# Modulation of FFN1 made tile by tile, with FFN1's first two chunks following each tile of h

## What was changed

The eight weight blocks of FFN1's modulation now hold one tile each of shift and scale, for all inputs. For each tile `ada_parts` makes products in four column groups of 32, ScalarE copies them (`read_parts`), `ada_sum` adds the four groups, and VectorE adds bias and gain (`mod_tile`). The queue holds three of the blocks, x in four pieces, chunks 0 and 1, then the other five blocks and chunk 2. The norm's factor no longer waits behind modulation products. h is made in tiles with two rotating buffers, both sequences' columns in each tile; chunks 0 and 1 both pass over a tile once it is made, and the modulation tiles 3 to 7 stand between these passes. The high split of chunk 1 now comes after two tiles and that of chunk 2 after all eight, the low split of chunk 0 stands ahead of tile 3, and chunk 2 gets a high buffer of its own. Small products whose results are not used (`keep_clock`) stand in the start. `ada_share` gives no products of the other vectors to chunk 0.

```diff
-    room = up + [DT - 2] * DT + up + [DT - 2 if m <= ADA_LAST else 0 for m in range(DT)]
+    room = [0] + up[1:] + [DT - 2] * DT + up + [DT - 2 if m <= ADA_LAST else 0 for m in range(DT)]
...
+            for i in range(FIRST):
+                load_ada_pe(i)
+            xs = a["x"].rearrange("p (t n) -> p t n", t=DT)
             for i in range(4):
-                load_ada_pe(i)
-            sp.dma_start(x[:], a["x"].rearrange("p (t n) -> p t n", t=DT)).then_inc(x_in, 16)
-            sp.dma_start(x_g[:], a["x_g"].rearrange("p (t n) -> p t n", t=DT)).then_inc(x_in, 16)
-            for i in range(4, 2 * ADA_BLOCKS):
-                load_ada_pe(i)
+                sp.dma_start(x[:, 2 * i:2 * i + 2], xs[:, 2 * i:2 * i + 2]).then_inc(x_in[i], 16)
             load_chunk(0)
             load_chunk(1)
+            for i in range(FIRST, DT):
+                load_ada_pe(i)
+            load_chunk(2)
             sp.dma_start(c_row[:], a["c"].rearrange("p (c k) -> p c k", c=NC_)).then_inc(c_in, 16)
-            load_chunk(2)
...
+            def read_parts(t):
+
+                act.wait_ge(part_done, t + 1)
+                if t >= 2:
+                    act.wait_ge(mod_done, t - 1)
+                copy(quads[t % 2], pn[:, t % 2, 0:2 * P]).then_inc(part_read, 1)
...
             norm_root(1, slice(0, 4))
...
             split_hi(0)
-            read_mod_rows(3)
-            act.wait_ge(shift_ready, 1)
             hi_tile(0)
-            hi_group(0)
-            for t in range(1, DT):
+            hi_tile(1)
+            split_hi(1)
+            hi_tile(2)
+            for t in range(FIRST, DT):
+                read_parts(t)
                 hi_tile(t)
-            split_hi(1)
+            split_hi(2)
...
+            def mod_tile(t):
+
+                dve.wait_ge(mod_done, t + 1)
+                to = mod[:, 0:2 * DT].rearrange("p (s t) c -> p s t c", s=2)[:, :, t]
+                bias = prmv("bias")[:, 0:2 * DT].rearrange("p (s t) -> p s t", s=2)[:, :, t].unsqueeze(2).broadcast_to([P, 2, NC_])
+                tt(to, pn[:, t % 2, 2 * P:2 * P + 2 * NC_].rearrange("p (s c) -> p s c", s=2), bias, ALU.add).then_inc(mod_read, 1)
+                dve.wait_ge(mod_read, t + 1)
+                st.step(v.tensor_scalar(mod[:, SC1 + t], mod[:, SC1 + t], 1.0, prmv("gain")[:, t:t + 1], ALU.add, ALU.mult))
...
-            for t in range(DT):
-                scale_tile(t)
...
+            scale_tile(0)
+            scale_tile(1)
+            lo_tile(0)
+            scale_tile(2)
+            lo_tile(1)
+            split_lo(0)
+            for t in range(FIRST, DT):
+                mod_tile(t)
+                scale_tile(t)
+                lo_tile(t - 1)
+            lo_tile(DT - 1)
+            st.step(v.tensor_copy(x_g[:], x[:, :, 0:GB]))
...
-            split_lo(0)
+            for c in range(1, EARLY):
+                split_lo(c)
...
+            def early(t, *chunks):
+
+                for part, made in enumerate((h_hi_ready, h_lo_ready)):
+                    pe.wait_ge(made, t + 1)
+                    for c in chunks:
+                        if part == 0 and t == 0:
+                            pe.wait_ge(hi_ready, c + 1)
                         for s in range(2):
-                            mm(bank(s), up_w(s)(whi[0], t), hl[:, t, part], start=(t == 0 and part == 0), stop=False)
...
+                            mm(bank(2 * c + s), up_w(s)(high(c), t), hl[:, t, part], start=(t == 0 and part == 0), stop=False)
...
+            def ada_parts(t):
+
+                pe.wait_ge(ada_pe_in[t], 16)
+                if t >= 2:
+                    pe.wait_ge(mod_read, t - 1)
+                for k in range(DT):
+                    j = k % 4
+                    ins = mm(pn[32 * j:32 * j + 32, t % 2, 0:2 * P], cs[:, k], ada_pe[t][:, 2 * P * k:2 * P * (k + 1)], start=(k < 4), stop=(k >= 4),
+                             tile_position=(0, 32 * j))
+                ins.then_inc(part_done, 1)
+
+            def ada_sum(t):
+                pe.wait_ge(part_read, t + 1)
+                for s in range(2):
+                    at = 2 * P + NC_ * s
+                    ins = mm(pn[:, t % 2, at:at + NC_], quads[t % 2][:, P * s:P * (s + 1)], prmv("sum"), start=True, stop=True)
+                ins.then_inc(mod_done, 1)
+
+            def keep_clock(n):
+
+                for _ in range(n):
+                    mm(acc[0][:, 0, 0:P], ident, ident, start=True, stop=True)
...
+            keep_clock(16)
+            for t in range(FIRST):
+                ada_parts(t)
+                keep_clock(4)
+                ada_sum(t)
+            for m in range(DT):
+                pe.wait_ge(sq_ready, m + 1)
+                keep_clock(6)
             mean_square(1, range(4))
...
+            keep_clock(4)
             spread_factor(1, range(4))
...
+            keep_clock(12)
+            early(0, 0)
+            early(1, 0)
+            early(0, 1)
+            early(1, 1)
+            for t in range(FIRST, DT):
+                ada_parts(t)
+                early_lo(0, t - FIRST)
+                ada_sum(t)
+                early(t - 1, 0, 1)
+            early_lo(0, *range(DT - FIRST, DT - 1))
+            early_lo(1, 0, 1)
+            early(DT - 1, 0, 1)
+            early_lo(0, DT - 1)
+            early_lo(1, *range(2, DT))
```

More of the change, by code:

```diff
@@ L48 @@
 UNITS = 2 * HT + DT
-ADA_PE = list(range(SC1, SC1 + DT)) + list(range(SH1, SH1 + DT))
-ADA_BLOCKS = len(ADA_PE) // 4
+ADA_PE = list(range(SH1, SH1 + DT)) + list(range(SC1, SC1 + DT))
+PIPED, EARLY = 2, 3
+FIRST = 3
 ADA_DVE = [m for m in range(MOD_TILES) if m not in ADA_PE]
@@ L72 @@
 PRM, PRM_N = layout(("ident", P), ("mean", P), ("steps", P), ("bias", MOD_TILES), ("gain", 4 * DT), ("skip", CT),
-                    ("lam", 3 * NT), ("c", DT * NC_))
+                    ("lam", 3 * NT), ("c", DT * NC_), ("sum", NC_))
 RK = 4 * HEADS * HD
@@ L128, in build @@
         h_g = sb("h_g", [P, DT, GB])
+        ada_pe0, c_pad = overlay([("ada_pe0", [P, SLOT], F32), ("c_pad", [P, DT, 32], F32)])
         cst = sb("cst", [P, CST_N])
@@ L138, in build @@
         hid_o, = overlay([("hid_o", [P, FT, 2, OS], F32R)])
+        ada_pe_et = overlay([(f"ada_pe{i}", [P, SLOT], F32) for i in (1, 2)])
         et = sb("et", [P, 2, NT, P])
@@ L191, in build @@
         sq, ssq = tmp, h32[0]
+        nts = (h32[1], tmp[0])
+        quads = [tmp[1][:, 2 * P * s:2 * P * (s + 1)] for s in range(2)]
         nt_ring = h32[1]
-        ada_pe = overlay([(f"ada_pe{i}", [P, SLOT], F32) for i in range(4)]) + late_slots
-        _, nt = overlay([("ada_pe_", [P, 2, SLOT], F32), ("nt", [P, DT, TOK], F32)])
+        ada_pe = [ada_pe0] + ada_pe_et + overlay([(f"ada_pe{i}", [P, SLOT], F32) for i in range(3, DT)])
         ut, kt, vt, u4, prod, rot = overlay([("ut", [P, 4, 512], F32), ("kt", [P, 4, 512], F32), ("vt", [P, 4, 512], F32),
@@ L211, in build @@
         hid = sb("hid", [P, HT, 2, TOK], F32R)
-        whi_late = [whi_c, whi[1], whi[0], whi_v]
+        whi_late = [whi_c, whi[0], whi[1], whi_v]
         whi_out = whi_late[0:3] + [whi_out3]
-        fam = et[:].rearrange("p r t n -> p (r t n)")
         sig = sig_
@@ L243, in build @@
         xo = x[:, :, 0:OS]
-        prm_in, c_in, x_in, lc_in, cst_in, bb_in, s0_in = (sem(n) for n in ("prm_in", "c_in", "x_in", "lc_in", "cst_in", "bb_in", "s0_in"))
+        prm_in, c_in, lc_in, cst_in, bb_in, s0_in = (sem(n) for n in ("prm_in", "c_in", "lc_in", "cst_in", "bb_in", "s0_in"))
+        x_in = [sem(f"x_in{i}") for i in range(4)]
         raw_in = [sem(f"raw_in{s}") for s in range(10)]
-        ada_in, ada_pe_in = [sem(f"ada_in{s}") for s in range(2)], [sem(f"ada_pe_in{i}") for i in range(2 * ADA_BLOCKS)]
-        ada_done, c_ready, cs_ready, mod_rows_done, mod_rows_ready, mod_rows_act, mod_pe_ready = (sem(n) for n in (
-            "ada_done", "c_ready", "cs_ready", "mod_rows_done", "mod_rows_ready", "mod_rows_act", "mod_pe_ready"))
+        ada_in, ada_pe_in = [sem(f"ada_in{s}") for s in range(2)], [sem(f"ada_pe_in{i}") for i in range(DT)]
+        ada_done, c_ready, cs_ready, mod_done, mod_read, x_g_ready = (sem(n) for n in (
+            "ada_done", "c_ready", "cs_ready", "mod_done", "mod_read", "x_g_ready"))
+        part_done, part_read, c_pad_clear = sem("part_done"), sem("part_read"), sem("c_pad_clear")
         hi_ready, lo_ready, hi_first, lo_first = (sem(n) for n in ("hi_ready", "lo_ready", "hi_first", "lo_first"))
@@ L312, in high @@
             if c < PROJ:
-                return whi[c % HI]
-            return {PU: whi_u, PU + 1: whi[0], PK: whi[1], PK + 1: whi[0], PV: whi[1], PV + 1: whi[0]}[c]
+                return (whi + [whi_u])[c] if c < EARLY else whi[(c - EARLY) % HI]
+            return {PU: whi_u, PU + 1: whi[1], PK: whi[0], PK + 1: whi[1], PV: whi[0], PV + 1: whi[1]}[c]
         def high_before(c):
-            return {PU + 1: PROJ - 2, PK: PROJ - 1, PK + 1: PU + 1, PV: PK, PV + 1: PK + 1}[c] if c >= PROJ else c - HI
```

(156 more changed lines are left out.)

6 lines of the change are left out of this document (2 added, 4 removed).

## What the kernel has to compute

```python
mod = silu(c) @ w_ada + b_ada
sh1, sc1, g1, sh2, sc2, g2, sh3, sc3, g3 = split(mod, 9)
h = rms_norm(x, norm_ffn1) * (1 + sc1) + sh1
a, b = split(h @ ffn1_w_in, 2)
x = x + 0.5 * g1 * ((silu(a) * b) @ ffn1_w_out)
# then token mixing (S5 and retention), a second feed-forward, a final norm
```

## Where the time went without the edit

| | us |
|---|---|
| median of 3 runs (range) | 688.14 (687.96 to 688.33) |
| the profiled execution's own time | 688.24 |
| its span, first to last instruction of the slowest core | 686.5 |
| spans of the other cores | 676.9 to 685.6 |
| TensorE busy | 640.0 (93%) |
| VectorE busy | 543.2 (79%) |
| ScalarE busy | 256.7 (37%) |
| GpSimd busy | 193.5 (28%) |

### One profiled run, no edit

How to read it: one execution, slowest core, us unless ns; L and a number is a source line. 1 busy time by engine, 2 the same in 40 slices (tenths; PEclk the granted TensorE clock), 3 DMA queues, 4 the chain that set the end, 5 groups by cost and what they waited for, 6 DMA issues and landing times.

```text
span 686.5 us, 8174 instructions; the slowest of 8 cores (676.9 to 686.5 us)
## 1 busy us (share of the span) xinstructions
PE 640.0 (93%) x3068; PEld 483.6 (70%) x3068; DVE 543.2 (79%) x804; ACT 256.7 (37%) x316; POOL 193.5 (28%) x278
## 2 busy tenths in 40 slices
PE   4799999999999899999999899999996995999994
PEld 0127888888887688888888689877874973666563
DVE  0348989999689899999996676557799678998874
ACT  1346234322211113221332345681301615877662
POOL 0000003999999999940000000340000000000000
PEclk9899999999999999999999999999999997999997
DMA  9995696879476665564754222322544349999970
GB/s 264 330 336 163 193 243 175 214 232 292 154 196 189 208 250 235 205 238 150 280 206 147 63 76 94 122 107 78 215 163 146 126 130 317 313 346 330 345 271 20
DMA packets 20631, 140.04 MB, mean 204 GB/s; under 512 B 2544, under 2 KB 2800, under 8 KB 5488
## 3 DMA queue, kind: packets, MB, share of 16 engines
q1 hardware_dynamic: 20592, 139.52, 62.2%
HBM read 138.61 MB, written 0.90 MB: 203 GB/s over the span
## 4 chain that ended last, share of the span: by engine, by line
PE 70%; DVE 13%; DMA 11%; issue 3%; ACT 2%; SPq 1%; DVEq 0%; ACTq 0%
PE acc L1372 26%; PE acc L1377 13%; PE acc L1728 5%; PE acc L1530 5%; DVE pn L784 4%; DMA late<-in_ada_pe 4%; DMA raw<-in_down 3%; DMA late_eighth<-in_down 3%; PE acc L1731 3%; PE acc L1410 2%; PE pn L1728 2%; PE pn L1530 2%; PE acc L1475 2%; DVE wlo L981 1%; DMA raw<-in_up 1%
## 5 line engine op out<-in xcount | busy, mean ns | idle before, releaser
L784 DVE SCALAR_TENSOR_TENSOR pn<-ada,c_row 128x1024 f32<-128x1024 f32 x144 | 184.0, 1278 | 3.2
L1372 PE MATMUL acc<-hl,whi 128*128 128x512 f32 x672 | 164.3, 396 | 0.0
L1372 PEld LDWEIGHTS acc<-hl,whi 128*128 128x128 f32 x672 | 126.6, 188 | 30.9
L507 ACT ACTIVATE whi<-raw 128x2048 fp32r<-128x2048 f32 (+2 forms) x48 | 81.1, 1693 | 60.9 <-DMA raw<-in_down 42.4
L981 DVE TENSOR_TENSOR wlo<-raw,whi 128x2048 fp32r<-128x2048 f32 (+2 forms) x41 | 83.9, 2047 | 12.9 <-ACT whi L507 10.5
L1377 PE MATMUL acc<-hl,wlo 128*128 128x512 f32 x336 | 85.5, 396 | 0.0
L1372 PE MATMUL acc<-hid,whi 128*128 128x512 f32 x308 | 74.6, 397 | 2.9 <-ACT whi L507 2.9
L1377 PEld LDWEIGHTS acc<-hl,wlo 128*128 128x128 f32 x336 | 63.3, 188 | 15.4
L507 ACT ACTIVATE hid<-h 128x512 fp32r<-128x512 f32 x22 | 13.9, 633 | 154.0 <-DVE h L1005 154.0
L1372 PEld LDWEIGHTS acc<-hid,whi 128*128 128x128 f32 x308 | 57.9, 189 | 17.7 <-ACT whi L507 3.7
L488 POOL TENSOR_TENSOR hl<-h,hl 128x256 fp32r<-128x256 f32 (+1 forms) x16 | 12.6, 789 | 142.1 <-ACT hl L507 141.9
(11 more groups left out here) (363 smaller groups left out, 1073.7 us busy)
## 6 DMA issues: line engine op xcount, KB each, us to landing
ada<-in_ada SPq DMA_DIRECT2D x36, 1024.0 KB, 6.1
raw<-in_up SPq DMA_DIRECT2D x30, 1024.0 KB, 9.0
raw<-in_down SPq DMA_DIRECT2D x16, 704.0 KB, 6.8
raw<-in_proj SPq DMA_DIRECT2D x8, 1024.0 KB, 4.9
late<-in_up SPq DMA_DIRECT2D x8, 1024.0 KB, 21.1
ada_pe<-in_ada_pe SPq DMA_DIRECT2D x4, 1024.0 KB, 11.7
late<-in_ada_pe SPq DMA_DIRECT2D x4, 1024.0 KB, 27.9
more<-in_up SPq DMA_DIRECT2D x4, 1024.0 KB, 17.0
```

The costliest lines, as they stand in the source:

```text
L507: return fn(out, in_, ACT.Copy, scale=scale)
L784: ins = stt(out=junk, in0=ada[i % 2][:, k], scalar=1.0, in1=c_row[:, c], op0=ALU.mult, op1=ALU.mult, accum_out=mod[:, ADA_DVE[2 * i + k], ...
L1372: mm(bank(n), w_of(whi[c % HI], t), rhs[:, t, part], start=(t == 0 and part == 0), stop=False)
```

## Forecast, written ahead of the run

The prediction took the head, before FFN1's first product, as the bound. Its sum was 688.1 - 4 (head) - 2 (half the overlap) + 1.5 (VectorE's later products) = 683.6; it predicted 683.5 us, between 677 and 690.

## On the chip

Run time went up by 0.74%.

| | before | after |
|---|---|---|
| median (us) | 688.14 | 693.61 |
| ratio, 95% interval | | 1.0074 [1.0054, 1.0094] |
| profiled execution: slowest core's span (us) | 686.5 | 692.5 |
| mean span of the eight cores (us) | 681.2 | 687.6 |

The change made the kernel slower by about 5 us, outside the range given.

What follows compares the result with a forecast made beforehand.

Steps and rivals of the forecast that it cites:

- What still bounds the head: Before FFN1's first product: x in near 22 us, first tile of h near 28, rounds begun near 33.
- The rounds: Five modulation tiles between products of chunks 0 and 1: 5.8 us each, begun near 33 us, ended near 62.
- the wait for chunk 1's low split: Among the 30 products remaining after the five rounds: TensorE waits 1.5 us for this split, which takes 2.29 us.
- The column groups: Modulation products in separate column groups: if they overlap, another 4 to 5 us saved; half, 2 us, was counted.
- The end of chunk 1: After the five rounds, 30 remaining products with a 1.5 us wait end near 70 us: 4 us saved.
- the sum's -4 for the head: Start to end of chunk 1: 4 us saved, as chunk 1 ends near 70 us where it ended at 74.2.
- -2 for the overlap: Modulation products in separate column groups: 2 us saved, half of the gain if they overlap.
- VectorE behind the head: VectorE, 98% busy there, takes products moved from beside chunk 0 onto later chunks: 1.5 us lost.
- The clock: Rounds with waits over 1 us drop the clock; products' second halves cost 8 us: about 692; slower in all 0.20.

## Review

### Why the prediction was wrong

The main cause of the measured outcome is the order of work in the head, the part up to the end of chunk 1: FFN1 started 13.5 us earlier, and its first up stage then took 16.5 us longer. Two places in that order cost most. 48 unused products stood on TensorE ahead of the norm's mean square; with 16 in their place the mean span of the cores fell by 3.9 us. And in each of five rounds the low part of one tile of h stood on VectorE behind the bias and scale of the next; put ahead of them, the mean span fell by 4.8 us. Either one put right brought the first up stage to its end earlier than in the kernel before. The work that VectorE no longer did in the start cost another 2.5 us further on.

The prediction was 683.5 us, and the time was 693.61: faster was forecast, slower came.

- **What still bounds the head.** The forecast had the first tile of h ready near 28 us and the rounds begun near 33. On the slowest core the first tile's high part was ready at 34.7 and the rounds began at 40.0. This is the step that failed. The forecast followed data and arithmetic (weights, x, squares, root, spread), and gave the unused products that keep TensorE going no time at all. They stand in TensorE's order ahead of the mean square: 48 of them took 10.98 us and ended 4 us after the last sum of squares. With 16 in place of 48 the mean span fell by 3.9 us. For the other 2.7 us there are two terms that no run parts: the last quarter of x landed near 23.9 us, where 22 was forecast, and VectorE's sums of the squares take about 0.8 us each.
- **The rounds.** In each of five rounds TensorE makes one tile of modulation and takes chunks 0 and 1 over a tile of h. 5.8 us a round was forecast, and 5.53 was measured. The wait in it, 2.2 us of VectorE less 0.94 of TensorE, was right: 1.2 us. So was the wait for chunk 1's low split, 1.43 us for 1.5. The round as a whole came out near by luck. The forecast put a tile's eight modulation products at 1.75 us one after another, by taking 14 rows of 0.44 us of the trace for 14 products; they are 14 records, and such a product has two (the kernel before has 64 records for 32 such products). One after another the eight would take about 3.5 us, an estimate from the same rows. In their column groups they overlapped and took 1.00. With the low part put ahead of the next scale the round took 4.09 us, so the order on VectorE and not the arithmetic was what made it long.
- **The column groups.** Overlap was forecast as worth 4 to 5 us in all, and 2 us went into the sum. The eight products of a tile did overlap, 1.00 us where the sum had 1.75. But other terms of the round were longer than forecast or had no price (the two low products 0.67 us and not 0.47, four products behind the wait 1.20 and not 0.94, the sums 0.46), and a round was only 0.27 us shorter than forecast, 1.3 us in five.
- **The end of chunk 1.** Forecast near 70 us or a little earlier, measured 76.2 on the slowest core, against 74.2 before. On the mean core the first up stage ended at 177.7 us, against 174.7 before: the sum's -4 for the head and -2 for the overlap came out as +2.9 together. With fewer unused products alone it ended at 173.2, with the low part ahead alone at 172.4, so it takes both costs to make this stage end later than before.
- **VectorE behind the head.** 1.5 us was forecast, 3.4 came, 3.0 of them by the end of FFN1. By 76 us VectorE had done 7.65 us less work than before. The new spread of its products over the chunks, alone in the kernel before, made that kernel slower by a ratio of 1.0037, 2.5 us. It puts 54 products where 53 stood in the second up stage and nine where eight stood in the second down stage, and TensorE waits there, 1.4 us more for the table that VectorE makes and about 1.3 us for splits. Putting the old spread back into the changed kernel brought both stages back and left the ratio where it was (1.0072), as TensorE then waited 1.45 us for a split in the first up stage. The mean span, against the kernel before on each chip, fell from 6.1 to 4.7 us above, so of the 2.5 us the old spread gave back 1.5 at most; no other spread was tried.
- **The clock**, named as the strongest way to slower, did not do it, though the time came near the 692 us given for that case. The waits of 1.2 us in the rounds did not lower it: from 40 to 76 us the granted clock was 1.00 on all eight cores, and eight products of chunk 0 and 1 took 1.87 us there, 0.234 each, the pace of full clock. On the slowest core it was 1.00 from its first record at 8 us to the end of the head, where it had been 0.83 at 50 to 60 us before. Two other cores read 0.69 and 0.87 at 20 to 30 us, and their mean squares began at 34.0 and 31.7 us, against 30.4 on the slowest.

The sum on the mean core, by stages: -13.5 + 16.5 + 0.1 + 1.3 + 1.6 + 0.4 = +6.4 us; the median of the slowest core rose by 5.5.

Left open: why leaving out six of VectorE's early products took only 0.6 us off the mean span and nothing off the late stages; and what the two repairs of the head and a better spread bring together.

### What to carry to other kernels

Work put on an engine only to keep it going takes its place in that engine's order: place it behind the operand it might delay, or size it to the wait it fills. When a stage is started early tile by tile, sum the loop through all the engines for one tile, and look at which operation of the tile before stands behind this tile's own. When sizing a loop by rows of a trace, count first how many records one product leaves. And when an engine that is nearly full loses time at one place, look for where its work lands: a stage that held no wait before can hold one after a single operation more.

### What the runs showed of the hardware

- The column of the granted clock can read 1.00 while products are slow. With no unused products in the start, TensorE was busy 2.26 us of the 10 ahead of 30 us, and the first products of 512 columns behind that started mostly 0.43 us apart. That is the pace of the kernel before at 51 to 54 us, where the granted clock was 0.50, the lower of its two levels (1.2 GHz); from about 37.4 us on they stood 0.23 apart. The column reads 1.00 throughout, but the trace's first record of the clock is at 37.4 us, and ahead of a first record the column shows nothing: there the products' own times have to be read. The Trainium skill, "TensorE: Matmul & The Clock Gate", section "Seeing it yourself", warns that the clock events of a trace have been unreliable; this run does not show that, as its record falls where the pace changes.
- Four column groups of 32 ran eight products over 256 columns in 1.00 us. One after another they would take about 3.5 us, an estimate from 0.44 us for one of a product's two records over 512 columns at a granted clock of 1.00, so the groups gave about 3.5 times. The two products behind such a group took 0.67 us, and two in a row of FFN1 take 0.47. The Trainium skill, "TensorEngine Tiling (Array Packing)", section "Key Properties", says that changing the tiling mode drains the engine; the 0.2 us agrees with that, without showing it.
- A VectorE operation over 8 columns took 0.22 us beside 0.74 for 504, and ScalarE's 0.29 beside 0.71. As the second starts before the first ends, the split of each tile into its two sequences added about 0.13 us to a pass of VectorE (0.87 for both) and 0.2 to one of ScalarE.
